# First set of a block-recursive MLP: the third inner product moves to second place

### Which function is being tuned?

```python
u = rmsnorm(h, norm_ffn_pre[layer])
ff = jnp.square(jax.nn.relu(u @ w_ffn_up[layer])) @ w_ffn_down[layer]   # 1024 -> 4096 -> 1024
h = h + rmsnorm(ff, norm_ffn_post[layer])
```

### Which lines change?

In the first set of each MLP the seven block products run in the order 0, 3, 1, 2, 4, 5, 6 in place of 0 to 6. Product 3 multiplies the second inner half (blocks 2 and 3 of X) with the chunk B21 as it was loaded; product 1 multiplies the difference of blocks 0 and 1 with a weight sum. The order of copies, subtractions and read-outs on ScalarE and VectorE, and the semaphore counts, follow. The other sets keep their order.

```diff
--- before.py
+++ after.py
@@ -1860,7 +1860,11 @@
         A_GROUP = (0, 1, 3, 2, 3, 2, 4)
         P_BANK = (0, 4, 0, 2, 0, 4, 0)
         ONTO = (2, 4, 5, 6)
-        SUM_BEFORE = {2: 1, 4: 3, 5: 2, 6: 5}
+        SUM_BEFORE = {2: 0, 4: 2, 5: 1, 6: 4}
+        PRODUCTS = ((0, 3, 1, 2, 4, 5, 6), tuple(range(7)))
+
+        def products_of(it):
+            return PRODUCTS[min(it, 1)]
         C_OF = ((0, 0), (2, 1), (2, 0), (0, 0), (2, 1), (2, 0), (0, 1))
         C_NEW = (0, 1, 2, 6)
         NEXT_TURN = (0, 2, 2, None)
@@ -1883,7 +1887,7 @@
 
         def a_count(c, it, g, p):
 
-            at = 5 * p + g if it else (2 * p + g if g < 2 else 2 * g + p)
+            at = 5 * p + g if it else 2 * (0, 2, 1, 3, 4)[g] + p
             return 74 * c + 10 * it + at + 1
 
         def unit_slot(first, it, s):
@@ -1895,7 +1899,7 @@
         def unit_source(it, s):
             if s < 4:
                 return ring[:, s, :]
-            return R[:, LAST_UNITS[s - 4] if it == SETS - 1 else UNIT_OF[s - 4], :]
+            return R[:, LAST_UNITS[s - 4] if it == SETS - 1 else UNIT_OF[products_of(it)[s - 4]], :]
 
         def mlp_pe(pe, first, c):
             uh, ul, wh, wl = DM
@@ -1908,11 +1912,12 @@
                 return ins
 
             def product(it, n):
-                wh_, wl_ = unit_slot(first, it, 4 + n)
-                weights(pe, unit(first, it, 4 + n))
+                at = products_of(it).index(n)
+                wh_, wl_ = unit_slot(first, it, 4 + at)
+                weights(pe, unit(first, it, 4 + at))
                 pe.wait_ge(sem("a_lo"), a_count(c, it, A_GROUP[n], 1))
                 if n in SUM_BEFORE:
-                    pe.wait_ge(sem("c_sum"), 49 * c + 7 * it + SUM_BEFORE[n])
+                    pe.wait_ge(sem("c_sum"), 49 * c + 7 * it + products_of(it).index(SUM_BEFORE[n]) + 1)
                 elif n == 0 and it:
                     pe.wait_ge(sem("c_sum"), 49 * c + 7 * it)
                 for p in range(2):
@@ -1938,7 +1943,7 @@
                         weights(pe, unit(first, it, s))
                         up(it, s, 0, T).then_inc(sem("w_used"), 1)
                 if it < SETS - 1:
-                    for n in range(7):
+                    for n in products_of(it):
                         product(it, n)
             last = SETS - 1
 
@@ -1976,10 +1981,10 @@
                 w = unit(first, it, s)
                 if s < 4:
                     e.wait_ge(slot_sems[s], 16 * ((26 if c else 10) + it + 1))
-                elif it < SETS - 1 and s - 4 in SUM_OF:
-                    e.wait_ge(sem("t_sum"), 28 * c + 4 * it + SUM_OF[s - 4])
+                elif it < SETS - 1 and products_of(it)[s - 4] in SUM_OF:
+                    e.wait_ge(sem("t_sum"), 28 * c + 4 * it + SUM_OF[products_of(it)[s - 4]])
                 else:
-                    r = LAST_UNITS[s - 4] if it == SETS - 1 else UNIT_OF[s - 4]
+                    r = LAST_UNITS[s - 4] if it == SETS - 1 else UNIT_OF[products_of(it)[s - 4]]
                     e.wait_ge(sem(f"in{r}"), 16 * (8 * c + it + 2))
                 e.wait_ge(sem("w_used"), w + 1)
                 e.activation(unit_slot(first, it, s)[0], unit_source(it, s), ACT.Copy).then_inc(sem("w_hi"), 1)
@@ -2007,16 +2012,16 @@
 
             relu(0, 0)
             left_hi(0, 0, 0)
-            left_hi(0, 1, 0)
             unit_hi(0, 4)
             relu(0, 1)
             left_hi(0, 0, 1)
             unit_hi(0, 5)
-            left_hi(0, 1, 1)
             relu(0, 2)
             left_hi(0, 2, 0)
             relu(0, 3)
             left_hi(0, 2, 1)
+            left_hi(0, 1, 0)
+            left_hi(0, 1, 1)
             unit_hi(0, 6)
             left_hi(0, 3, 0)
             left_hi(0, 3, 1)
@@ -2104,10 +2109,11 @@
                 e.wait_ge(sem("a_hi"), a_count(c, it, g, p))
                 e.tensor_tensor(A_lo[:, p, to, :], src[:, p, at, :], A_hi[:, p, to, :].bitcast(F32), ALU.subtract).then_inc(sem("a_lo"), 1)
 
-            def gather(it, k):
-                used(e, unit(first, it, 4 + k))
-                if it or k:
-                    e.wait_ge(sem("c_sum"), 49 * c + 7 * it + k)
+            def gather(it, at):
+                used(e, unit(first, it, 4 + at))
+                if it or at:
+                    e.wait_ge(sem("c_sum"), 49 * c + 7 * it + at)
+                k = products_of(it)[at]
                 t0, hf = C_OF[k]
                 for j in range(2):
                     o, b = ffo[:, t0 + j, half(hf)], bank[P_BANK[k] + j][:, :]
@@ -2119,19 +2125,18 @@
                 s3(it, 0)
                 if it == 0:
                     left_lo(0, 0, 0)
-                    left_lo(0, 1, 0)
                     unit_lo(0, 4)
                     squared(0, 1)
                     s3(0, 1)
                     left_lo(0, 0, 1)
                     unit_lo(0, 5)
+                    left_lo(0, 2, 0)
+                    left_lo(0, 2, 1)
+                    s1_s2(slice(0, 2))
+                    left_lo(0, 1, 0)
                     left_lo(0, 1, 1)
-                    left_lo(0, 2, 0)
-                    squared(0, 3)
-                    s1_s2(slice(0, 2))
-                    left_lo(0, 2, 1)
+                    unit_lo(0, 6)
                     gather(0, 0)
-                    unit_lo(0, 6)
                     left_lo(0, 3, 0)
                     left_lo(0, 3, 1)
                     unit_lo(0, 7)
```

### What did one profiled run look like?

The page is one execution under the profiler, slowest core; times in us unless marked ns, Lnnn a source line. Parts: engine busy times, 40 slices in busy tenths (PEclk is TensorE's granted clock), DMA queues, the critical chain, the costliest instruction groups (busy, mean ns, idle before and its releaser), DMA issues.

```text
span 1497.3 us, 24353 instructions
## 1 busy us (share of the span) xinstructions
PE 1414.3 (94%) x9585; PEld 1186.0 (79%) x9585; DVE 1094.7 (73%) x1759; ACT 778.7 (52%) x1346; POOL 343.0 (23%) x277
## 2 busy tenths in 40 slices
PE   5999989999899999999999998999989999999998
PEld 4777777888778788888887887888868788888886
DVE  4378656777776788888867736677548688898876
ACT  5554425444544555555445634788645555544543
POOL 0100113332202234444302001211101144434300
PEclk8999999999999999999999999999989999999999
DMA  6223200000053222233313232000043123333311
GB/s 234 85 84 89 81 14 2 2 1 31 29 197 141 85 89 71 95 112 113 113 56 112 71 127 84 2 2 2 2 141 113 60 69 111 112 113 113 112 57 57
DMA packets 33186, 119.39 MB, mean 80 GB/s; under 512 B 3760, under 2 KB 3888, under 8 KB 33072
## 3 DMA queue, kind: packets, MB, share of 16 engines
q1 hardware_dynamic: 30960, 110.94, 21.2%
q10 hardware_dynamic: 2112, 6.89, 1.3%
HBM read 115.71 MB, written 2.10 MB: 79 GB/s over the span
## 4 chain that ended last, share of the span: by engine, by line
PE 83%; DVE 10%; ACT 4%; issue 2%; DMA 0%; ACTq 0%; DVEq 0%; POOL 0%; POOLq 0%
PE bank L376 21%; PE bank L378 21%; PE bank L377 21%; PE bank L2830 2%; PE bank L2845 2%; PE bank L1196 2%; PE bank L2814 1%; PE bank L2820 1%; PE bank L1178 1%; DVE ffo L490 1%; PE bank L2413 1%; PE bank L1142 1%; PE bank L1186 1%; PE bank L2378 1%; PE bank L1082 1%
## 5 line engine op out<-in xcount | busy, mean ns | idle before, releaser
L2229 POOL TENSOR_TENSOR R<-R 128x1024 f32<-128x1024 f32 x56 | 166.9, 2980 | 311.8 <-DMA R<-in_wstream_dram 309.6
L376 PE MATMUL bank<-uh_m,wh_m 128*128 128x512 f32 (+2 forms) x576 | 213.6, 371 | 2.1 <-DVE ul_m L497 2.1
L378 PE MATMUL bank<-uh_m,wl_m 128*128 128x512 f32 (+2 forms) x576 | 213.3, 370 | 0.0
L377 PE MATMUL bank<-ul_m,wh_m 128*128 128x512 f32 (+2 forms) x576 | 213.3, 370 | 0.0
L2090 DVE TENSOR_TENSOR wl_m<-R,wh_m 128x1024 fp32r<-128x1024 f32 x104 | 137.7, 1324 | 53.6 <-ACT wh_m L1985 53.6
L376 PE MATMUL bank<-wh_m,A_hi 128*128 128x512 f32 x392 | 156.1, 398 | 7.3 <-issue 7.3
L377 PE MATMUL bank<-wl_m,A_hi 128*128 128x512 f32 x392 | 154.5, 394 | 0.0
L378 PE MATMUL bank<-wh_m,A_lo 128*128 128x512 f32 x392 | 154.4, 394 | 0.0
L1985 ACT ACTIVATE wh_m<-R 128x1024 fp32r<-128x1024 f32 x104 | 109.1, 1049 | 41.3 <-PE bank L378 38.3
L376 PEld LDWEIGHTS bank<-uh_m,wh_m 128*128 128x128 f32 x576 | 108.4, 188 | 20.5 <-DVE ul_m L497 3.0
L2114 DVE TENSOR_TENSOR ffo<-bank,ffo 128x512 f32<-128x512 f32 x180 | 115.3, 680 | 11.0 <-PE bank L378 9.8
(11 more groups left out here) (443 smaller groups left out, 3254.4 us busy)
## 6 DMA issues: line engine op xcount, KB each, us to landing
ring<-in_wstream_dram SPq DMA_DIRECT2D x136, 512.0 KB, 3.6
R<-in_wstream_dram SPq DMA_DIRECT2D x64, 512.0 KB, 4.9
rowbuf<-in_rows_dram ACTq DMA_DIRECT2D x6, 512.0 KB, 3.8
xres<-in_x_dram SPq DMA_DIRECT2D x4, 512.0 KB, 6.9
xres<-in_x_dram ACTq DMA_DIRECT2D x1, 2048.0 KB, 10.8
out_dram<-xres SPq DMA_DIRECT2D x8, 256.0 KB, 2.0
prerow<-in_rows_dram ACTq DMA_DIRECT2D x3, 512.0 KB, 5.0
con<-in_consts_dram SPq DMA_DIRECT2D x1, 873.5 KB, 13.1
```

Of the source, the lines that this page charges most:

```text
L376: pe.matmul(out, lh, rh, start=start, stop=False, skip_group_check=onto)
L377: pe.matmul(out, lh, rl, start=False, stop=False, skip_group_check=onto)
L378: return pe.matmul(out, ll, rh, start=False, stop=stop, skip_group_check=onto)
L2229: g.sig(e.tensor_tensor(R[:, dst, :], R[:, x, :], R[:, y, :], ALU.subtract), sem("t_sum"), 28 * c + 4 * it + k)
```

### How fast was the old version?

| what | value |
|---|---|
| time, median of 3 (lowest to highest) | 1502.35 us (1501.84 to 1504.54) |
| the profiled execution: time, span | 1499.11 us, 1497.3 us |
| TensorE busy | 1414.3 us, 94% of the span |
| VectorE busy | 1094.7 us, 73% |
| ScalarE busy | 778.7 us, 52% |
| GpSimd busy | 343.0 us, 23% |
| idle time of TensorE ahead of the first matmul of block products (L376, 392 of them) | 7.3 us in all |
| first set, first network: ScalarE copies the second half's block (L2001) | starts at 496.78 us, 0.63 us |
| first set, second network: TensorE idle ahead of the third product | 3.67 us |

### Did it help?

Change in run time: +0.6%.

| | before | after |
|---|---|---|
| first comparison: median (lowest to highest), runs | 1502.35 us (1500.1 to 1504.54), 7 | 1512.2 us (1508.08 to 1514.21), 7 |
| ratio, 95% interval | | 1.006 (1.0046 to 1.0075) |
| second comparison, told below | 1504.78 us (1500.4 to 1506.52), 13 | 1510.12 us (1507.11 to 1514.52), 10 |
| ratio, 95% interval | | 1.004 (1.0027 to 1.0054) |
| profiled execution: time, span | 1499.11 us, 1497.3 us | 1513.51 us, 1511.7 us |

The account below looks back on a forecast made before the run. TensorE bounds the stretch, with VectorE feeding it in the first set. A fifth product 1.3 us late plus 2.3 us at the low clock gives 3.6 us per network, twice 7.2 us: 1509.5 us, range 1503.5 to 1513.

Parts of the forecast that it names:

- The third place is relieved: First set, third product: TensorE's 3.67 us idle and low clock there would go, as the left subtractions leave this place.
- Two products run almost back to back: Start of the first set: product 3 needs neither GpSimd nor the difference, so two products follow almost without a wait.
- VectorE's work from the fourth weight's subtraction to the fifth product, 7.0 us: First set: left subtractions 0.75 us, three read-outs of 1.28 us, two weight subtractions of 1.21 us, together 7.0 us.
- That subtraction ends at 507.1: VectorE's subtraction of the fourth weight, first set: ends at 507.1, where before it ended at 505.67.
- The moved pair of small left subtractions: VectorE, first set: two small left subtractions, 0.75 us, now ahead of the fourth weight's subtraction.
- The wait for ScalarE's copy of the second half: VectorE, first set, ahead of the fourth weight's subtraction: loses about 0.65 us waiting for this copy.
- TensorE idles about 4.1 us and the clock falls: Ahead of the fifth product, first set: about 4.1 us idle, more than the 3.67 us after which the clock was low.
- A slow fifth product costs 2.3 us more: Fifth product, first set: running slow after the wait adds 2.3 us to its start 1.3 us late.
- Per network 3.6 us: First set of each network: late start and slow fifth product cost 3.6 us, twice, 7.2 us in all.
- The later sets absorb nothing: Later sets of each network: no such idle time to absorb the loss, so all 7.2 us stay.
- The named way to a time that is not slower: First set: subtractions avoid GpSimd's sum (about 2 us back), clock stays high; 0.7 us gained per network, 1501 us.

Follow-up runs that it names:

- second comparison: The kernels before and after, both unchanged, measured a second time: after 1510.12 us beside before 1504.78 us, ratio 1.004.

### Why was the prediction right?

The forecast was 1509.5 us, 7.2 us slower; measured were 9.9 us (1512.2 against 1502.35 us, ratio 1.006) and, in a second comparison, 5.3 us (1510.12 against 1504.78 us, ratio 1.004). The main cause of the loss: with product 3 in second place, products 2 and 4, which add into the same pair of PSUM banks, follow each other in the first set of each network. TensorE must wait 3.61 us ahead of product 4 until VectorE has read product 2 out, and then runs product 4 at the low clock (granted clock 0.50, the level of 1.2 GHz). With product 4 in banks of its own, which leaves the sum of products 2 and 4 out of the result, and everything else as in the change, the kernel took 1499.55 us beside 1502.46 us for the kernel before; with products 2 and 3 swapped and nothing else of the change, which makes the same neighbours, it took 1506.44 us and the wait was again 3.61 us. What came with product 3 to second place is not the cause: with product 4 in banks of its own the seventh product starts 20.63 us after the first, before 22.97 us. Both kernels were traced twice; the first and the second pair of traces below are these.

- *The third place is relieved.* Right. The one wait of 3.67 us became 1.15 and 1.52 us, and the clock stayed high there: the fourth product starts 11.67 us after the first, before 14.61 us. This gain of 2.9 us per network is what the wait ahead of the fifth product gives back.
- *Two products run almost back to back.* Right: the second starts 3.00 us after the first, before 2.80 us.
- *VectorE's work from the fourth weight's subtraction to the fifth product, 7.0 us, as the sum of rows of before.* Measured 6.69 us (511.15 to 517.84). The sum counted each row whole, while neighbouring VectorE rows overlap: read-outs of 1.28 us and subtractions of 1.21 us follow each other at 1.2 and 1.13 us.
- *That subtraction ends at 507.1, 11.8 us after the first product.* Measured 11.6 us, but by other terms. The moved pair of small left subtractions took 1.30 us in place of 0.75, and the weight subtraction behind it 1.76 where one clear of GpSimd takes 1.21: GpSimd's sums of left blocks (1.67 us) now run beside them; the later pair, 3.43 us before, took 2.28. Against the lengths clear of GpSimd (0.75, 1.21, and 1.3 us for the later pair, an estimate from a single subtraction of its size, 0.69 us) the three are 2.1 us too long in all, as the one pair was before: the collision with GpSimd moved rather than went away. The wait for ScalarE's copy of the second half, put at 0.65 us, came out so: VectorE has the sums of left blocks and the subtractions of the second half behind it 4.10 us after the first product, before 3.44 us. The Trainium skill, in "SBUF — State Buffer", section "SBUF: two separate sides", says that a VectorE operation with two SBUF inputs and a GpSimd operation that reads SBUF take a shared pair of ports as an exclusive lock; these lengths agree with it, 1.76 us beside GpSimd's work and 1.21 us without it for a subtraction of the same size. No run takes GpSimd's work away, so this step is read from overlapping rows and not shown by an experiment.
- *TensorE idles about 4.1 us and the clock falls.* Measured 3.61 us, with the low clock behind it in every case seen: four with the change, and two with products 2 and 3 swapped alone. With 14 matmuls added inside the wait the fifth product started at the same 18.30 us and took 2.84 us in place of 5.25; the kernel took 1504.0 us. The Trainium skill describes the mechanism in "TensorE: Matmul & The Clock Gate", section "HAM oscillation — how this bites in real kernels": waits between groups of matmuls let the clock fall, and the next group starts cold. The traces agree, with matmuls of 0.63 us where 0.39 is usual.
- *A slow fifth product costs 2.3 us more.* Measured 2.5 us in one trace (5.25 against 2.72 us), 1.5 to 1.7 us in another (4.42 and 4.22 us). This term is not a constant: with the same wait of 3.61 us, the clock came back after four groups in one execution and after three in another.
- *Per network 3.6 us.* Measured 3.5 and 3.7 us in the first pair of traces, 2.7 and 2.1 us in the second. Two networks: 7.2 and 4.8 us. That the first pair gives the forecast 7.2 again is partly luck: the fifth product started 0.8 and 1.0 us later than before, where 1.3 us were forecast, and the low clock cost 2.7 us (2.5 on the fifth product, 0.2 on the first group of the sixth), where 2.3 us were.
- *The later sets absorb nothing.* Right: in either kernel a set takes 40.9 to 41.0 us from the seventh product of the one before to its own, in all six later sets of both networks.
- *The named way to a time that is not slower: the left subtractions no longer meet GpSimd's sum and the clock stays high.* Neither came. They still met it, for 1.15 us less than before on that pair, not 2; and even with a wait cut to 2.67 us the clock fell.

What stays open is the rest of the 9.9 us of the first comparison. In its pair of traces 7.2 us lie outside the two first sets, 4.3 of them ahead of the first network, in code that is the same in both, and 2.8 after the last block products of the first network, ahead of the second. In the second pair the spans differ by 7.2 us, 4.8 us of them in the first sets; the first network starts 0.5 us later, and 2.0 us more lie between the networks. The first stretch does not go with the change: with the change and one read-out moved up the first network starts at 494.71 us, earlier than in both traces of before (495.28 and 496.07). The stretch from the seventh product to the second network is 656.76 and 659.27 us before, and 658.31 to 661.82 us in the six traces of kernels with the change or a part of it; the longest is that of the kernel with banks of its own, the fastest of them. Two traces of the kernel before differ by 3.5 us in their spans. So nothing outside the first sets is shown to belong to the change, a cost of some 2 us between the networks is not excluded, and what makes these stretches differ is not known.

### What carries over to other kernels?

When products share accumulators, a new order must be checked for neighbours on one accumulator as well as for operands that are ready earlier: a neighbour puts the whole read-out, and all that the reading engine still has queued ahead of it, on TensorE's path. Count the backlog of the reading engine from its last release, not the read-out alone: here the read-out is 1.28 us and the wait 3.61 us. A wait of this length also costs what TensorE loses at the low clock afterwards, so the price of a wait is two terms, and independent matmuls inside it took away the second: with 14 of them the fifth product took 2.84 us in place of 5.25, though it started no earlier.

### What did the runs show that was not expected?

With the last read-out moved ahead of one weight subtraction TensorE idles 2.67 us ahead of the fifth product, and the low clock followed here as well: in the first network that product took 4.41 us. In the second network it began at the high clock, with matmuls of 0.39 us, and fell 1.4 us later, to 0.63 us:

```profile
1197.31 0.47 PE L376 MATMUL bank<-wh_m,A_hi 128*128 128x512 f32 x1 [2.67 <-DVE ffo L2120]
...
1198.08 0.39 PE L376 MATMUL bank<-wh_m,A_hi 128*128 128x512 f32 x1
...
1198.68 0.63 PE L378 MATMUL bank<-wh_m,A_lo 128*128 128x512 f32 x1
```

With the wait of 3.61 us the fifth product took between 4.22 and 5.26 us from one execution to another. Shorter waits, of 1.15 and 1.52 us with a product between them, were not followed by it in any of these traces. What decides whether and for how long the clock falls stays open.
